# The depthwise convolution of a bidirectional mLSTM block as sixteen 32x32 tiles of TensorE's array

### Which function is being tuned?

```python
D_MODEL, BATCH, SEQ, CONV_WIDTH, CHUNK, N_HEADS, HEAD_DIM = 1024, 4, 4096, 5, 128, 4, 256

u = rms_norm(h, norm_in_g[l])
proj = jnp.einsum('bsd,de->bse', u, w_in[l])
pool_x, pool_z, m_x, m_z = jnp.split(proj, [D_POOL, 2 * D_POOL, 2 * D_POOL + D_MLSTM], axis=-1)
y_pool = pool_mixer(pool_x, pool_w[l], pool_scale[l]) * jax.nn.silu(pool_z)
y_m = mlstm_branch(m_x, ...) * jax.nn.silu(m_z)
h = h + jnp.einsum('bse,ed->bsd', jnp.concatenate([y_pool, y_m], axis=-1), w_out[l])
return rms_norm(h, norm_out_g)

def mlstm_branch(u, ...):
    c = jax.nn.silu(centred_depthwise_conv(u, conv_w, conv_b))    # 5 taps, 1024 channels
    q = headwise(c, w_q)                                          # blocks of 4 channels
    k = headwise(c, w_k)
    v = headwise(u, w_v)
    gates = einsum('bsc,ncg->nbsg', concatenate([q, k, v]), w_gates) + b_gates
    h = mlstm_chunkwise(forward) + mlstm_chunkwise(backward)      # chunks of 128 positions
    h = (h - mean(h)) * rsqrt(var(h) + EPS)
    return h * mh_norm_w + skip_w * c
```

### What does the change do?

The 1024 channels of the mLSTM part are permuted in the weights on the host, within each four chunks: 32-channel piece i of chunk j and piece j of chunk i change places. So the four 32-channel pieces that belong in output chunk i lie in the 32 rows i of the four input chunks. The convolution takes four chunks at a time. For each tap it issues sixteen matmuls of 32x32 weights, one for each pair of row group i and column group j; row group i writes to ring bank i, column group j to its 32 partitions. A step `conv` of the first chunk of four now waits until the last three banks are free as well, does all four chunks, and the steps of the other three do nothing on TensorE. The values (`vt`) write their columns in permuted order, so that everything behind has the channels in their places. In the list, convolutions stand in groups of four and count 0.55 each instead of 1.1; in blocks 1 to 7 the first group stands behind the sixth projection.

```diff
--- before.py
+++ after.py
@@ -17,6 +17,9 @@
 BAND_END_AT = [542, 671, 801, 933]
 N_BAND = 1072
 N_TPE = 9
+CG = 32
+NG = 128 // CG
+CONV_LEN = 0.55
 
 
 
@@ -68,20 +71,26 @@
     return [s for st in steps for s in [st] + behind.get(st, [])]
 
 
+def conv_group(b, g):
+
+    return (CONV_LEN * NG, [("conv", b, g * NG + i) for i in range(NG)])
+
+
 def a_list(b):
 
     out = [(0.0, [("edge", 0)] if b == 0 else [("halo", b)] + ([("edge", 7)] if b == 7 else []))]
     if b == 0:
         for cc in range(8):
             out.append((2.0, ([("cd", cc)] if cc >= 2 else []) + [("mx", 0, cc), ("mxh", cc)] + ([("xstat", 4 + cc)] if cc in (1, 2) else [])))
-            if cc >= 1:
-                out.append((1.1, [("conv", 0, cc - 1)]))
-        out.append((1.1, [("conv", 0, 7)]))
+            if cc >= NG and cc % NG == 0:
+                out.append(conv_group(0, cc // NG - 1))
+        out.append(conv_group(0, 8 // NG - 1))
         return out
     for cc in range(8):
         out.append((1.7, [("mx", b, cc)]))
-    for cc in range(8):
-        out.append((1.1, [("conv", b, cc)]))
+        if cc >= NG + 1 and cc % NG == 1:
+            out.append(conv_group(b, cc // NG - 1))
+    out.append(conv_group(b, 8 // NG - 1))
     if b >= 4:
         out.append((0.0, [("cst", b)]))
         for cc in range(8):
@@ -155,7 +164,7 @@
 
 
 
-LENGTH = {"mx": 1.73, "conv": 1.08, "q": 0.25, "gate": 1.6, "gc": 0.7, "vt": 0.22, "cT": 0.45, "S": 0.45, "B": 0.67, "U": 0.25,
+LENGTH = {"mx": 1.73, "conv": CONV_LEN, "q": 0.25, "gate": 1.6, "gc": 0.7, "vt": 0.22, "cT": 0.45, "S": 0.45, "B": 0.67, "U": 0.25,
           "px": 1.73, "pz": 1.75, "mz": 1.75, "band": 0.35}
 
 
@@ -1553,19 +1562,28 @@
             op.then_inc(s["pe_mx"], 1)
         elif kind == "conv":
             b, cc = a
-            pe.after("act", "mx", b, cc)
-            pe.wait_ge("pool_cd", cc + 1 if b == 0 else 8)
+            if cc % NG:
+                continue
+            for i in range(1, NG):
+                bank_free(pe, "mm", 4, ("conv", b, cc + i))
+            pe.after("act", "mx", b, cc + NG - 1)
+            pe.wait_ge("pool_cd", cc + NG if b == 0 else 8)
             if b == 0:
-                pe.after("act", "mxh", cc)
+                pe.after("act", "mxh", cc + NG - 1)
                 pe.wait_ge("pool_edge", 1)
             else:
                 pe.after("pool", "halo", b)
             if b == 7:
                 pe.wait_ge("pool_edge", 2)
-            ps = mm(pe, k, *st)
-            for j in range(5):
-                op = e.matmul(ps[:], lhsT=k.CD[:, cc * 5 + j, :], rhs=k.MXT[b % 2][:, cc, j:j + 512], start=(j == 0), stop=(j == 4))
-            op.then_inc(s["pe_conv"], 1)
+            banks = [mm(pe, k, "conv", b, cc + i) for i in range(NG)]
+            for tap in range(5):
+                for i in range(NG):
+                    rows = slice(i * CG, (i + 1) * CG)
+                    for j in range(NG):
+                        op = e.matmul(banks[i][j * CG:(j + 1) * CG, :], lhsT=k.CD[rows, (cc + j) * 5 + tap, rows],
+                                      rhs=k.MXT[b % 2][rows, cc + j, tap:tap + 512], start=(tap == 0), stop=(tap == 4))
+                    if tap == 4:
+                        op.then_inc(s["pe_conv"], 1)
         elif kind == "q":
             b, cc = a
             pe.after("act", "conv", b, cc)
@@ -1610,7 +1628,8 @@
             ps = mm(pe, k, *st)
             for c4 in range(4):
                 cc = half * 4 + c4
-                op = e.matmul(ps[:, c4 * 128:(c4 + 1) * 128], lhsT=k.MXT[b % 2][:, cc, 2 + i * 128:130 + i * 128], rhs=k.BDV[:, cc, :],
+                out = ps[:].rearrange("p (a i j c) -> p a i j c", i=NG, j=NG, c=CG)[:, c4 // NG, :, c4 % NG, :]
+                op = e.matmul(out, lhsT=k.MXT[b % 2][:, cc, 2 + i * 128:130 + i * 128], rhs=k.BDV[:, cc, :].rearrange("p (i c) -> p i c", c=CG),
                               start=True, stop=True)
             op.then_inc(s["pe_vt"], 1)
         elif kind == "UU":
@@ -1785,6 +1804,11 @@
     return o
 
 
+def _mixed(a):
+
+    return np.ascontiguousarray(np.swapaxes(a.reshape((8 // NG, NG, NG, CG) + a.shape[1:]), 1, 2).reshape(a.shape))
+
+
 def _pvec(v):
     return np.ascontiguousarray(np.asarray(v, np.float32).reshape(-1, 128).T)
 
@@ -1800,11 +1824,12 @@
     w_pxT = np.ascontiguousarray(w_in0[:, 0:D].T)
     conv_w0, w_g, b_g = f(conv_w)[0], f(w_gates)[0], f(b_gates)[0]
     w4 = np.zeros((128, 32, 4), np.float32)
-    for n, w in enumerate((f(w_q)[0], f(w_k)[0], f(w_v)[0])):
+    w_v4 = _mixed(np.repeat(f(w_v)[0], 4, axis=0))[::4]
+    for n, w in enumerate((f(w_q)[0], f(w_k)[0], w_v4)):
         blocks = w.reshape(8, 32, 4, 4)
         w4[:, 8 * n:8 * n + 8, :] = np.transpose(blocks, (1, 3, 0, 2)).reshape(128, 8, 4)
-    w4[:, 24:32, :] = np.transpose(f(w_v)[0].reshape(8, 32, 4, 4), (1, 2, 0, 3)).reshape(128, 8, 4)
-    w_mx = np.ascontiguousarray(np.transpose(w_in0[:, 2 * D:3 * D].reshape(8, 128, 4, 256), (2, 1, 0, 3)))
+    w4[:, 24:32, :] = np.transpose(w_v4.reshape(8, 32, 4, 4), (1, 2, 0, 3)).reshape(128, 8, 4)
+    w_mx = np.ascontiguousarray(np.transpose(_mixed(w_in0[:, 2 * D:3 * D].T).T.reshape(8, 128, 4, 256), (2, 1, 0, 3)))
     bmask = np.kron(np.eye(32, dtype=np.float32), np.ones((4, 4), np.float32))
     tri = np.tril(np.ones((128, 128), np.float32))
     cst = np.ascontiguousarray(np.concatenate([tri.T, tri, np.ones((128, 128), np.float32), np.tril(tri, -1)], 1))
@@ -1816,8 +1841,9 @@
         dF = 1 if flip else 0
         dR = 1 - dF
         xl = x[b][::-1] if flip else x[b]
-        cw = conv_w0[::-1] if flip else conv_w0
+        cw = _mixed((conv_w0[::-1] if flip else conv_w0).T).T
         wg16 = np.concatenate([w_g[dF][:, 0:4], w_g[dR][:, 0:4], w_g[dF][:, 4:8], w_g[dR][:, 4:8]], 1)
+        wg16 = np.concatenate([wg16[0:2 * D], _mixed(wg16[2 * D:3 * D])], 0)
         wg_h = np.ascontiguousarray(np.transpose(wg16.reshape(24, 128, 16), (1, 0, 2)).reshape(128, 24 * 16))
         bias16 = np.concatenate([b_g[dF][0:4], b_g[dR][0:4], b_g[dF][4:8], b_g[dR][4:8]])
         small = np.concatenate([_pvec(f(conv_b)[0]), _pvec(f(mh_norm_w)[0]), _pvec(f(skip_w)[0]), np.ascontiguousarray(np.transpose(cw.reshape(5, 8, 128), (2, 1, 0)).reshape(128, 40)),
```

### Where does the old version spend its time?

One profiled execution on the slowest core, in us unless ns is written; L12 is line 12 of the kernel. 1 busy time (PEld: TensorE's weight loads), 2 busy tenths in 40 slices (PEclk: granted clock), 3 DMA queues, 4 the chain that ended last, 5 costly groups with the idle time before them and its releaser, 6 DMA issues.

```text
span 758.4 us, 16684 instructions; the slowest of 8 cores (741.9 to 758.4 us)
## 1 busy us (share of the span) xinstructions
PE 680.0 (90%) x5268; PEld 429.8 (57%) x5268; DVE 418.7 (55%) x979; ACT 381.9 (50%) x668; POOL 272.7 (36%) x337
## 2 busy tenths in 40 slices
PE   5899999999898698978868879999999999999886
PEld 4556555564555355535547546666666666666452
DVE  5434454334537566737636675555464756566663
ACT  5475464856568357547644434543444334444431
POOL 4563030303053143246055053233444444333581
PEclk8799999999999799989989999999999999999998
DMA  8737893949739924957967763767566566466522
GB/s 247 234 112 138 199 176 65 188 107 170 208 105 180 230 66 112 206 142 127 212 150 147 118 164 75 141 156 151 123 156 136 159 116 162 132 152 151 118 85 83
DMA packets 85893, 111.83 MB, mean 147 GB/s; under 512 B 45408, under 2 KB 58848, under 8 KB 84272
## 3 DMA queue, kind: packets, MB, share of 16 engines
q1 hardware_dynamic: 79840, 100.01, 53.8%
q0 software_dynamic: 5968, 10.76, 10.7%
HBM read 77.02 MB, written 34.62 MB: 147 GB/s over the span
## 4 chain that ended last, share of the span: by engine, by line
PE 63%; DMA 10%; POOL 8%; DVE 7%; issue 6%; ACT 3%; SPq 1%; DVEq 0%; POOLq 0%; ACTq 0%
PE ps_mm L1551 14%; PE ps_mm L1762 12%; PE ps_mm L1719 12%; DMA SR_s<-sb_sr 7%; PE ps_mm L1567 6%; PE ps_mm L1707 4%; POOL sb_tt L1006 3%; POOL sb_ym L1014 3%; PE ps_bb L1658 2%; DVE sb_tt L1452 2%; PE ps_pd L1671 2%; DMA sb_ut<-sb_xn 2%; DMA sb_wst<-w_mx 2%; PE ps_bb L1655 1%; DVE sb_cs L1413 1%
## 5 line engine op out<-in xcount | busy, mean ns | idle before, releaser
L1551 PE MATMUL ps_mm<-sb_ut,sb_w_mx 128*128 128x512 bf16 (+1 forms) x512 | 125.0, 394 | 11.0 <-DMA sb_ut<-sb_xn 5.6
L1413 DVE SCALAR_TENSOR_TENSOR sb_cs<-sb_cs,sb_gd,ps_pd 128x257 f32<-128x257 f32 x224 | 97.8, 479 | 33.5 <-PE ps_pd L1671 31.5
L1174 ACT ACTIVATE sb_cb<-sb_cs,sb_gd 128x514 bf16<-128x514 f32 x120 | 84.9, 717 | 14.9 <-DVE sb_cs L1413 12.4
L1551 PEld LDWEIGHTS ps_mm<-sb_ut,sb_w_mx 128*128 128x128 bf16 x512 | 50.1, 101 | 67.1 <-issue 19.4
L1567 PE MATMUL ps_mm<-sb_mxt,sb_cd 128*128 128x512 bf16 x320 | 78.4, 379 | 8.3 <-DVE sb_sr L1381 5.9
L1113 ACT ACTIVATE sb_mxt<-ps_mm 128x512 bf16<-128x512 f32 (+1 forms) x64 | 37.8, 595 | 81.5 <-PE ps_mm L1551 81.3
L1472 DVE TENSOR_TENSOR sb_oo<-ps_mm,sb_oo 128x512 f32<-128x512 f32 x32 | 22.1, 692 | 88.8 <-PE ps_mm L1762 88.8
L1006 POOL TENSOR_TENSOR sb_tt<-sb_tt,sb_c 128x1024 f32<-128x1024 f32 x12 | 25.6, 2130 | 116.1 <-DVE sb_tt L1452 116.1
L1762 PE MATMUL ps_mm<-sb_w_out,sb_ym 128*128 128x512 bf16 x256 | 60.5, 379 | 4.9 <-POOL sb_ym L1014 4.9
L1707 PE MATMUL ps_mm<-sb_w_px,sb_utp 128*128 128x512 bf16 x240 | 58.4, 387 | 5.4 <-DVE sb_sr L1381 5.4
L1762 PE MATMUL ps_mm<-sb_w_out,sb_ypt 128*128 128x512 bf16 x256 | 60.5, 379 | 0.2 <-ACT sb_spz L1197 0.2
(11 more groups left out here) (182 smaller groups left out, 1309.2 us busy)
## 6 DMA issues: line engine op xcount, KB each, us to landing
sb_xt<-xl SPq DMA_DIRECT2D x32, 512.0 KB, 6.7
sb_oo<-xl SPq DMA_DIRECT2D x16, 512.0 KB, 3.9
out<-sb_oo SPq DMA_DIRECT2D x15, 512.0 KB, 2.7
HF_s<-sb_hf SPq DMA_DIRECT2D x14, 512.0 KB, 9.5
sb_hf<-HF_s SPq DMA_DIRECT2D x14, 512.0 KB, 8.2
VAR_s<-sb_var SPq DMA_DIRECT2D x16, 257.0 KB, 4.7
sb_wst<-w_mx SPq DMA_DIRECT2D x4, 1024.0 KB, 17.1
UT_s<-sb_ut SPq DMA_DIRECT2D x8, 512.0 KB, 5.9
```

Of the source, the lines that this page charges most:

```text
L1174: e.activation(out=k.CB[T % 2][h][:, :, :], in_=k.CS[h][:, :, :], func=AF.Copy, scale=k.GD[:, T - 16, 4 * d + h:4 * d + h + 1]).then_inc(s ...
L1413: e.scalar_tensor_tensor(out=k.CS[h][:, dc, :], in0=k.CS[h][:, dc, :], scalar=scale, in1=k.PD[:, dc, 0:257], op0=ALU.mult, op1=ALU.add).th ...
L1551: op = e.matmul(ps[:, 0:n], lhsT=k.WMX[:, cc // 2, kc, (cc % 2) * 128:(cc % 2 + 1) * 128], rhs=k.UT[b % 2][:, kc, 2:2 + n], start=(kc == 0 ...
```

### What were the times without the change?

| | |
|---|---|
| time, median of 3 | 751.48 us (748.32 to 759.98) |
| span of the profiled execution, slowest core | 758.4 us (cores: 741.9 to 758.4) |
| TensorE busy | 680.0 us, 90% |
| VectorE, ScalarE, GpSimd busy | 55%, 50%, 36% |
| convolution matmuls (L1567) | 320, 78.4 us |
| chain that ended last | PE 63%, DMA 10%, POOL 8%, DVE 7% |
| DMA | 111.83 MB, mean 147 GB/s |

### Did it help?

The edit cost 2.2% of the run time.

The changed kernel takes 768.44 us (median; 761.51 at the lowest), the kernel before 750.09 us. One of the changed kernel's four executions, 805.84 us, was slow on one die and is left out of the ratio; the others took 761.5, 765.9 and 771.0 us. The ratio is 1.0218 with a 95% interval of 1.014 to 1.030: slower by about 2%, where I had forecast 747 us and a range of 732 to 766.

A forecast was written before the change was run, and what follows sets the result against it. TensorE was taken to bound the kernel from 40 to 200 us. Gross savings of 21 and 13 us, less 1.7 to 2.3 us a group, left 3 us and about 2 us: 751.5 to 747 us, range 732 to 766.

The forecast's parts named there:

- What bounds the stage: From 40 to 200 us TensorE bounds the kernel, busy over 37 of 40 us; from 200 to 360 us only 31 to 36.
- The saving: Per group of four convolutions, 4.3 us become 2.2 us: 2.1 us saved, 21 us over ten groups, 13 us over six.
- pairs at 15 ns: In the convolution groups, weight load and matmul pairs streaming at 15 ns give another 12 us; faster by over 2%: 0.19.
- The idle around a group: Ring waits around each group: about 1.0 us in front, 0.7 us behind, table load 0.6 us; 1.7 to 2.3 us given back.
- the copy of a projection: In front of a group the last projection's eviction, copied in 0.60 us, is exposed: about 1.0 us of TensorE waiting.
- The clock: TensorE's granted clock around the convolution groups: the prediction has no term for it and gives no size.
- The way to the slower side: Small weight loads don't overlap: 50 ns or more a pair, 4 us a group, plus ring stalls: 770 us; slower by over 2%: 0.17.
- The list: Changed order of the steps in the blocks: the prediction has no term for it and gives no size.

### Why was the prediction wrong?

The forecast was 747 us, from a saving of 34 us of TensorE time and nearly as much given back; measured were 768.4 us, 2.2% more than before (1.4 to 3.0%).

**The main cause.** A group of sixteen-tile convolutions starts only when all four banks of the PSUM ring are empty and leaves all four full, so TensorE stands idle before and behind it, and about a short group between two such gaps its clock falls to the lower level, 1.2 GHz. In the traces the whole loss lies between 28 us and the gates of block 4, a stretch that took 184.3 us instead of 177.0 (means of eight cores). Its ten groups took 1.28 instead of 4.34 us each and saved 31 us. Idle time took back 24 us (32.8 instead of 9.1), 18 of them directly beside the convolutions. The clock, 0.91 instead of 1.00, took 14 to 17 us, the lower figure for the time in which TensorE had work. Together that is 7 to 10 us more than before; measured are 7.3. The price of holding the ring was also measured by itself: with full-array convolutions and the same list, taking and filling four banks at once instead of one at a time took the kernel from 767.5 to 797.4 us, 30 us. That the clock's loss comes from the idle, and not from the small matmuls, is read from the traces; no run removed the idle and kept these tiles.

From the gates of block 4 to those of block 7, where six groups stand beside the scan, 18 us were saved and the stretch took 149.7 us as before. The clock was the same there, 0.97, and the idle beside the groups fell, from 6.5 to 3.3 us; the idle elsewhere rose from 12.6 to 28.3 us. A kernel with full-array convolutions and the old list in these blocks, as fast as the kernel before (ratio 1.000), took 145.1 us for the stretch in its trace, so the loss there may be nearer 5 us than none. From the gates of block 7 to the end nothing was gained or lost (396.1 and 395.8 us). The traces thus account for 7 of the 16 us (2.2%) by which the times differ; the kernel before was profiled in its longest execution, and where the other 9 us lie is not shown.

**What bounds the stage.** The prediction said that TensorE bounds the kernel up to 200 us, since it is busy over 37 of 40 us. That was true of the kernel before and said little of the changed one. With TensorE's work cut, every hand-over that 4.3 us of convolution, one bank at a time, had hidden came to light: VectorE emptying the values, ScalarE's table load, four SiLUs in a row. The Trainium skill, TensorEngine Tiling (Array Packing), PSUM Bottleneck, says that after a 4x speedup of TensorE the copy out of PSUM may become the bottleneck. The trace agrees: TensorE fills four banks in 1.3 us, and ScalarE takes 1.28 us for the table and 2.42 us for the four SiLUs. With 64x64 tiles and two banks at a time the kernel still took 762.0 us, with 52.6 us of idle, most of it away from the convolutions. So beyond the ring, the other engines' pace may hold the blocks at about the old time; no run here made ScalarE or VectorE faster to find out.

**The saving.** It was forecast as 2.1 us a group, from 25 ns for a pair of weight load and small matmul in the gates. A pair on alternating tiles took 16 ns, so a group took 1.28 us and saved 3.1. This term was too small by a third, 15 us in all, towards a faster kernel. The prediction had named this case, pairs at 15 ns, as good for another 12 us; the pairs came and the 12 us did not. The Trainium skill, TensorEngine Tiling (Array Packing), Instruction Overhead, gives about 60 cycles for each matmul, which at 2.4 GHz is an estimate of 25 ns; the gates show just that (64 pairs in 1.62 us), and the sixteen tiles do not: there the measurement decides.

**The idle around a group.** It was forecast as 1.7 to 2.3 us a group. Over the ten groups before the gates of block 4 the idle beside the convolutions rose by 18 us, 1.8 us a group: the size was right there, on average. The spread was not: on each core some groups, with steps that use other banks in front, had none or next to none, and the first group of blocks 1 to 4 had 1.0 to 4.0 us in front and 2.1 us behind, the table load included. In front it was in some cases VectorE emptying the values that was waited for (1.87 us at one group), and not, as the prediction had it, the copy of a projection. For the six groups beside the scan the term was wrong: beside them idle fell by 3 us, and the saved time was lost away from them.

**The clock.** This is the step that failed: the term was missing, put at nothing without a reason, and it decided the sign. Without it the stretch before the gates of block 4 has 31 us saved less 24 us given back, 7 us faster; with it the stretch was 7.3 us slower. The prediction took the idle as lost time only and never asked whether TensorE would keep its clock through it. In one group with 1.87 us of idle in front and 2.13 us behind, the clock behind it read 0.54, and eight transposes took 1.01 us instead of 0.61; in a group with work on both sides it stayed at 1.00. On all eight cores the first group of each of the blocks 1 to 4, with at least 1.0 us in front and 2.1 us behind, had the lower level beside it. Where full-array matmuls of 4.3 us stood in the same places the clock fell less, to 0.96 over the stage. With the groups moved behind all the projections and the old estimates, but the same tiles, it fell to 0.90, and that kernel took 777.0 us, 2.8% more than the kernel before, run beside it.

**The way to the slower side.** The prediction had named 770 us for it, close to what was measured, but by another way: small weight loads that don't overlap, at 50 ns a pair. They overlap well. That 770 and 768 are near each other is chance.

**The list.** The prediction passed over the changed order of the steps. With full-array convolutions the new list alone cost 2.1% (767.5 us), all of it behind the gates of block 4: applied in blocks 0 to 4 only it cost nothing (ratio 1.000, 0.996 to 1.005). In the kernel with tiles the old places did not help, so the list is not named as the cause there. But beside the scan it stays a rival: with the new list and full-array convolutions the idle away from the convolutions is 26.2 us there, close to the changed kernel's 28.3, and with the old list 9.1 to 12.6. The groups of four can't be split to test it. What stays open is how much of that idle is the list's in the changed kernel, and the part of the clock's loss that would be there with larger matmuls.

### What carries over to other kernels?

Before TensorE's work is packed into a burst, look at who empties the PSUM banks: a burst that needs the whole ring exposes one drain before it and one after it. In the stretch where this decided the time, idle took back 24 of the 31 us that 3.4 times faster convolutions had saved, and the lower clock the rest and more. Idle time of TensorE is not only its own length: check the granted clock behind each gap, and count the work that then runs at the lower level. Where such a group can't be avoided, steps that use other banks on both sides of it are worth a try: the groups of the projection's stage that had them, as at 87.85 and 124.61 us on one core, cost neither idle nor clock. No run here placed such steps on purpose.

### What did the runs show of the hardware?

- Sixteen 32x32 tiles with 512 columns, five times over on four output banks, took 1.28 us a group, where twenty matmuls of the full array took 4.34 us: 3.4 times faster, 16 ns for each weight load and matmul.
- TensorE stops at times in a long row of short instructions. With 320 small matmuls in a row it stopped, on core 5, once or twice in each row, often after 128 of them, 256 instructions with their weight loads, for up to 6.3 us, 51.6 us in 24 breaks. In the changed kernel, with 80 a group, this happened on four of the eight cores, once on each and always after 76 matmuls of the same group, for 1.15 to 3.06 us (2.52 on core 5). With the groups in the old places it happened on seven cores, always after 65 matmuls of another group. At each of these eleven breaks a transfer of 16 KB on the queue that the profile calls instruction began within 1.2 us of the break's start. That the instructions came too slowly is thus likely and not shown; the profile names no releaser. That queue moved 0.74 MB before, 0.87 MB with the change and 1.36 MB with the groups four times over:

```profile
198.34 1.31 PE L1583 MATMUL ps_mm<-sb_mxt,sb_cd 32*32 32x512 bf16 x76 [1.32 <-DVE sb_vaf L1363]
202.17 0.40 PE L1583 MATMUL ps_mm<-sb_mxt,sb_cd 32*32 32x512 bf16 x4 [2.52 <-issue]
...
q8 instruction: 53, 0.87, 0.5%
```

- In the changed kernel the granted clock was at the lower level at or right behind each group that had 1.0 to 4.0 us of idle in front and 2.1 us behind, on all eight cores (four groups a core). At the two groups of block 0, with 1.35 and 1.55 us in front and 0.8 to 1.3 us behind, it fell on some cores and not on others. With 0.84 us in front and none behind it stayed at 1.00 on all cores, as around the group at 164.68 us on core 5.

```profile
164.00:168.00 4.00, 3.32 (x99) 2.69 (x100) 1.08 (x2) 2.49 (x5) 0.00 (x0) 1.00 0.55 107
...
188.00:192.00 4.00, 3.40 (x24) 2.09 (x25) 3.22 (x5) 3.12 (x6) 1.42 (x3) 0.62 0.48 48
```

The second line is behind the group at 184.09 us, with 1.05 us of idle in front and 2.13 us behind.

- Idle on one side alone can do it as well, when it is longer. With the groups in the old places one group had 3.65 us of idle in front and none behind, and on all eight cores the clock fell there. On core 5 the group itself then took 2.30 us instead of 1.28, from its start to that of the next step:

```profile
252.46 2.37 PE L1582 MATMUL ps_mm<-sb_mxt,sb_cd 32*32 32x512 bf16 x80 [3.65 <-ACT sb_var L1188]
254.76 0.39 PE L1673 MATMUL ps_bb<-sb_vaf,sb_st 128*128 128x257 bf16 x1
```
